# A final RMS norm moved into the output eviction of a two-layer transformer trunk

### What does this kernel compute?

```python
def rms_norm(x, g):
    xf = x.astype(jnp.float32)
    y = xf * lax.rsqrt(jnp.mean(xf * xf, axis=-1, keepdims=True) + EPS)
    return (y * g.astype(jnp.float32)).astype(x.dtype)
...
        gate, up = jnp.split(h2 @ w_ffn_in[l], 2, axis=-1)
        x = x + g2 * ((jax.nn.silu(gate) * up) @ w_ffn_out[l])
...
    y_prompt = rms_norm(xp, final_g)
...
    y_sample = rms_norm(xs, final_g)
```

### What does the change do?

The final norm is done in another order. X is multiplied by the gain in place, on VectorE, as soon as it has been squared (`gained`). The squares are summed by token: matmuls with a 128-token block of squares as the weights and one column of ones as the moving operand leave each token's sum on its own partition (`stat_tok`), the root is taken of one to four such columns (`root_tok`, RTOK), and the transposes read X itself (`out_turn`). The root is the per-partition scale of the eviction (`ev_out` on both engines), into six output slots YB that lie where XNB lay. The last tile is worked on as two stretches of 256 tokens for blocks 6 and 7, and the turns of 128 tokens are put between the groups of matmuls. The product and the transposes of this end rotate over four PSUM banks instead of five, since a fourth bank holds sums.

```diff
+    RTOK = sb("RTOK", [128, 12], F32)
...
-    XNB = HY[:, :, :].rearrange("p k n -> p (k n)").bitcast(F32).rearrange("p (i n) -> p i n", i=12)
+    YB = HY[:, :, :].rearrange("p k n -> p (k n)").bitcast(F32).rearrange("p (i n) -> p i n", i=6)
...
+
+    STRETCH = ((0, 512), (512, 1024), (1024, 1280), (1280, 1536))
+    NF = ("nf",)
+    NF_BANK = (6, 7, 5, 4)
...
-        def next_bank():
+        def stat_tok(m, t):
+
+            e.wait_ge(*act_sq.at((NF, t, m)))
+            parts = [(t, 0, 4)] if t < 2 else [(2, 0, 2), (3, 2, 4)] if m < 6 else [(t, 0, 2)]
+            for s, b0, b1 in parts:
+                key = ("stat", NF, s)
+                if m == 0:
+                    for w in psum.take(key, NF_BANK[s]):
+                        e.wait_ge(*w)
+                for b in range(b0, b1):
+                    ins = e.matmul(PS[:, NF_BANK[s], b - b0:b - b0 + 1], SQB[state["sq"] % 4][:, b * 128:(b + 1) * 128], ONES[:, 0:1],
+                                   start=(m == 0 and b == b0), stop=(m == 7 and b == b1 - 1))
+            state["sq"] += 1
+            if m < 7:
+                ins.then_inc(*pe_sq.up((NF, t, m)))
+            else:
+                ins.then_inc(*psum.fill(("stat", NF, t)))
+
+        def next_bank(n=5):
             state["fb"] += 1
-            return state["fb"] % 5
+            return state["fb"] % n
...
-        def out_transposes(t, cc):
+        def out_turn(c):
+            s = min(c // 4, 2) if c < 10 else 3
             for half in range(2):
-                bk = next_bank()
-                key = ("yT", t, cc, half)
+                bk = next_bank(4)
+                key = ("yT", c, half)
                 for w in psum.take(key, bk):
                     e.wait_ge(*w)
-                e.wait_ge(*dve_xn.at((t, half * 4 + 3)))
-                for kk in range(4):
-                    ins = e.transpose(PS[:, bk, kk * 128:(kk + 1) * 128],
-                                      XNB[:, xn_slot(t, half * 4 + kk), cc * 128:(cc + 1) * 128], IDF[:])
+                for k in range(4 * half, 4 * half + 4):
+                    e.wait_ge(*dve_xn.at((k, min(s, 2) if k < 6 else s)))
+                    ins = e.transpose(PS[:, bk, (k % 4) * 128:(k % 4 + 1) * 128], X[:, k, c * 128:(c + 1) * 128], IDF[:])
...
-                banks = [next_bank() for t in range(NT)]
+                banks = [next_bank(5 if l == 0 else 4) for t in range(NT)]
...
+                            if l == 0:
+                                stat(tag, m - 1, t)
+                            else:
+                                stat_tok(m - 1, t)
...
+        turns = {(6, 1): (0, 1), (7, 1): (2, 3), (6, 2): (4, 5), (7, 2): (6,), (6, 3): (7,), (7, 3): (8, 9)}
+        for s, (lo, hi) in enumerate(STRETCH):
+            for m in (6, 7):
+                bk = next_bank(4)
+                for w in psum.take(("fo", 1, m, s), bk):
                     e.wait_ge(*w)
                 for part, (kb, nk) in enumerate(FO_PARTS):
-                    pk = ("fo", l, 3, part)
+                    pk = ("fo", 1, 3, part)
                     e.wait_ge(*ring_in[slot_of[pk]].at(pk))
                     for k in range(nk):
-                        ins = e.matmul(PS[:, bk, :], ring(pk)[:, k, m % 2 * 128:m % 2 * 128 + 128],
-                                       ACTB[:, kb + k, tile(t)], start=(kb + k == 0), stop=(kb + k == NFF - 1))
-                    if part < 2 and (m, t) == FO_LAST[-1]:
-                        ins.then_inc(*pe_piece.up(pk))
+                        ins = e.matmul(PS[:, bk, 0:hi - lo], ring(pk)[:, k, m % 2 * 128:m % 2 * 128 + 128],
+                                       ACTB[:, kb + k, lo:hi], start=(kb + k == 0), stop=(kb + k == NFF - 1))
                     if part == 1:
-                        for (m1, t1) in late:
-                            stat(tag, m1, t1)
-                        late = [(m, t)]
-                ins.then_inc(*psum.fill(("fo", l, m, t)))
-                piece_end[pk] = ("fo", l, m, t)
-                if l == 1 and (m, t) == (6, 2):
-                    for cc in range(4):
-                        out_transposes(0, cc)
-        out_transposes(1, 0)
-        stat(("nf",), 7, 2)
-        for cc in range(1, 4):
-            out_transposes(1, cc)
-        for cc in range(4):
-            out_transposes(2, cc)
+                        for (m1, s1) in late:
+                            stat_tok(m1, s1)
+                        late = [(m, s)]
+                ins.then_inc(*psum.fill(("fo", 1, m, s)))
+                for c in turns.get((m, s), ()):
+                    out_turn(c)
+        stat_tok(7, 3)
+        out_turn(10)
+        out_turn(11)
...
-            e.activation(out=SQB[n % 4], in_=X[:, m, tile(t)], func=AF.Square).then_inc(*act_sq.up((tag, t, m)))
+            lo, hi = STRETCH[t] if tag == NF and m >= 6 else (t * 512, t * 512 + 512)
+            e.activation(out=SQB[n % 4][:, 0:hi - lo], in_=X[:, m, lo:hi], func=AF.Square).then_inc(*act_sq.up((tag, t, m)))
...
-        def ev_out(t, cc):
-            key = ("yT", t, cc, 1)
-            c = 4 * t + cc
-            e.wait_ge(*psum.full(key))
-            if stg_user[cc % 2] is not None:
-                e.wait_ge(*stg_out[cc % 2].at(stg_user[cc % 2]))
-            stg_user[cc % 2] = ("y", c)
-            e.activation(out=STG[:, cc % 2, 512:1024], in_=PS[:, psum.bank(key), :], func=AF.Copy).then_inc(*psum.empty(key))
+        def root_tok(s):
+
+            cs = slice(STRETCH[s][0] // 128, STRETCH[s][1] // 128)
+            e.wait_ge(*psum.full(("stat", NF, s)))
+            e.activation(out=RTOK[:, cs], in_=PS[:, NF_BANK[s], 0:cs.stop - cs.start], func=AF.Ln, scale=1.0 / D,
+                         bias=EPSB[:]).then_inc(*psum.empty(("stat", NF, s)))
+            e.wait_ge(*psum.emptied(("stat", NF, s)))
+            e.activation(out=RTOK[:, cs], in_=RTOK[:, cs], func=AF.Exp, scale=-0.5).then_inc(*act_rstd.up((NF, s)))
+
+        def ev_out(c):
+            key = ("yT", c, 1)
+            if c >= 6:
+                e.wait_ge(*y_out[c - 6].at(c - 6))
+            e.wait_ge(*act_rstd.now())
+            e.wait_ge(*psum.full(key))
+            e.activation(out=YB[:, c % 6, 512:1024], in_=PS[:, psum.bank(key), :], func=AF.Copy,
+                         scale=RTOK[:, c:c + 1]).then_inc(*psum.empty(key))
...
+        for s in range(4):
+            for m in (6, 7):
+                sq(NF, m, s)
+                if s > 0 and m == 6 and s < 3:
+                    root_tok(s - 1)
+                for c in {(6, 1): (0, 1), (7, 1): (2, 3), (6, 2): (4, 5), (7, 2): (6,), (6, 3): (7,)}.get((m, s), ()):
+                    ev_out(c)
+                if (m, s) == (6, 3):
+                    root_tok(2)
+        ev_out(8)
+        ev_out(9)
+        root_tok(3)
+        ev_out(10)
+        ev_out(11)
...
-        def last_norm(t, ks):
-            e.wait_ge(*act_rstd.at((("nf",), t)))
-            for k in ks:
-                if t * 8 + k >= 12:
-                    t0, k0 = divmod(t * 8 + k - 12, 8)
-                    e.wait_ge(*psum.full(("yT", t0, 3, k0 // 4)))
-                e.scalar_tensor_tensor(out=XNB[:, xn_slot(t, k), :], in0=X[:, k, tile(t)], scalar=SVT[:, 48 + k:49 + k],
-                                       in1=rstd(("nf",), t), op0=ALU.mult, op1=ALU.mult).then_inc(*dve_xn.up((t, k)))
-
-        def ev_out(t, cc):
-            key = ("yT", t, cc, 0)
-            c = 4 * t + cc
-            e.wait_ge(*psum.full(key))
-            e.wait_ge(*stg_out[cc % 2].at(("y", c - 2) if c >= 2 else ("ktok", 1, 1, 2 + c)))
-            e.tensor_copy(out=STG[:, cc % 2, 0:512], in_=PS[:, psum.bank(key), :]).then_inc(*psum.empty(key))
+        def gained(m, t):
+
+            lo, hi = STRETCH[t] if m >= 6 else (t * 512, t * 512 + 512)
+            e.wait_ge(*act_sq.at((NF, t, m)))
+            e.tensor_scalar(out=X[:, m, lo:hi], in0=X[:, m, lo:hi], scalar1=SVT[:, 48 + m:49 + m], scalar2=None,
+                            op0=ALU.mult).then_inc(*dve_xn.up((m, t)))
+
+        def ev_out(c):
+            key = ("yT", c, 0)
+            if c >= 6:
+                e.wait_ge(*y_out[c - 6].at(c - 6))
+            e.wait_ge(*act_rstd.at((NF, min(c // 4, 2) if c < 10 else 3)))
+            e.wait_ge(*psum.full(key))
+            e.tensor_scalar(out=YB[:, c % 6, 0:512], in0=PS[:, psum.bank(key), :], scalar1=RTOK[:, c:c + 1], scalar2=None,
+                            op0=ALU.mult).then_inc(*psum.empty(key))
...
+        def resid_last(m, s):
+            key = ("fo", 1, m, s)
+            lo, hi = STRETCH[s]
+            e.wait_ge(*psum.full(key))
+            e.scalar_tensor_tensor(out=X[:, m, lo:hi], in0=PS[:, psum.bank(key), 0:hi - lo], scalar=modap(1, 5, m, min(s, 1)),
+                                   in1=X[:, m, lo:hi], op0=ALU.mult, op1=ALU.add).then_inc(*psum.empty(key))
...
-            for n, (m, t) in enumerate(FO_LAST):
-                resid(("fo", l, m, t), l, 5, m, t)
...
-            ev_out(2, cc)
```

(97 more changed lines are left out.)

### What does the profiler show before the change?

One profiled execution on the slowest core, in us unless ns is written; L12 is line 12 of the kernel. 1 busy time (PEld: TensorE's weight loads), 2 busy tenths in 40 slices (PEclk: granted clock), 3 DMA queues, 4 the chain that ended last, 5 costly groups with the idle time before them and its releaser, 6 DMA issues.

```text
span 1472.2 us, 23401 instructions; the slowest of 8 cores (1460.1 to 1472.2 us)
## 1 busy us (share of the span) xinstructions
PE 1316.2 (89%) x7794; PEld 669.6 (45%) x7794; DVE 565.3 (38%) x1057; ACT 574.0 (39%) x848; POOL 89.4 (6%) x179
## 2 busy tenths in 40 slices
PE   1658988888999999999997998788999999999996
PEld 1434444555444444444443444445444444444445
DVE  1134785664651222221114487464561211111125
ACT  1336447778461111111126555878472111111112
POOL 3010000000001111100000000000000000000000
PEclk9658999899999999999999999999999999999997
DMA  9480423435055766643223232000033222332214
GB/s 164 130 122 30 73 44 62 69 59 84 4 87 87 123 106 116 114 78 55 43 40 50 66 65 44 15 2 2 1 58 58 52 46 47 58 54 40 40 25 172
DMA packets 34160, 95.15 MB, mean 65 GB/s; under 512 B 7680, under 2 KB 10880, under 8 KB 34048
## 3 DMA queue, kind: packets, MB, share of 16 engines
q0 software_dynamic: 24784, 74.82, 30.9%
q1 hardware_dynamic: 9264, 18.83, 4.1%
HBM read 157.96 MB, written 10.49 MB: 114 GB/s over the span
## 4 chain that ended last, share of the span: by engine, by line
PE 72%; DVE 9%; ACT 7%; issue 7%; DMA 5%; SPq 1%; DVEq 0%; ACTq 0%; POOLq 0%
PE PS L756 26%; PE PS L783 8%; PE PS L739 6%; PE PS L716 5%; PE PS L429 4%; PE PS L549 4%; PE PS L796 3%; PE PS L809 3%; ACT ARENA L970 3%; DMA STG<-xin 3%; PE PS L457 2%; PE PS L533 2%; PE PS L402 2%; PE PS L391 1%; PE PS L471 1%
## 5 line engine op out<-in xcount | busy, mean ns | idle before, releaser
L756 PE MATMUL PS<-HY,RING 128*128 128x512 bf16 x1728 | 378.9, 379 | 1.4 <-DVE ARENA L1376 1.4
L756 PEld LDWEIGHTS PS<-HY,RING 128*128 128x128 bf16 x1728 | 167.1, 98 | 202.8 <-issue 6.9
L980 ACT ACTIVATE XB<-PS 128x512 bf16<-128x512 f32 x132 | 70.7, 596 | 371.0 <-PE PS L756 330.5
L970 ACT ACTIVATE ARENA<-PS,NBA 128x1024 bf16<-128x1024 f32 x176 | 186.2, 1114 | 40.0 <-PE PS L534 38.5
L1376 DVE TENSOR_TENSOR ARENA<-PS,XB 128x512 bf16<-128x512 f32 x132 | 84.4, 684 | 224.9 <-PE PS L756 167.0
L852 ACT ACTIVATE SQ<-X 128x512 bf16<-128x512 f32 x120 | 72.9, 626 | 249.3 <-DVE X L1369 248.8
L1369 DVE SCALAR_TENSOR_TENSOR X<-PS,MOD,X 128x512 f32<-128x512 f32 x96 | 72.0, 750 | 217.0 <-PE PS L796 149.7
L549 PE MATMUL PS<-ARENA 128*128 128x129 bf16 x1408 | 124.8, 230 | 24.5 <-DVE TMPF L1326 23.5
L429 PE MATMUL PS<-HY,RING 128*128 128x512 bf16 x576 | 135.5, 385 | 6.5 <-DVE TMPF L1193 5.5
L783 PE MATMUL PS<-ARENA,RING 128*128 128x512 bf16 x576 | 127.9, 379 | 0.7 <-DVE ARENA L1376 0.7
L549 PEld LDWEIGHTS PS<-ARENA 128*128 128x128 bf16 x1408 | 86.9, 102 | 75.0 <-issue 71.9
(11 more groups left out here) (150 smaller groups left out, 1277.8 us busy)
## 6 DMA issues: line engine op xcount, KB each, us to landing
RING<-w_ffn_in POOLq DMA_DIRECT2D x44, 512.0 KB, 6.4
RING<-w_ada POOLq DMA_DIRECT2D x24, 512.0 KB, 9.2
STG<-w_ada POOLq DMA_DIRECT2D x24, 512.0 KB, 6.2
RING<-w_in POOLq DMA_DIRECT2D x18, 512.0 KB, 8.1
RING<-w_ffn_out POOLq DMA_DIRECT2D x16, 512.0 KB, 6.1
STG<-xin SPq DMA_DIRECT2D x12, 512.0 KB, 4.2
yout<-STG SPq DMA_DIRECT2D x12, 512.0 KB, 2.9
RING<-w_out POOLq DMA_DIRECT2D x8, 512.0 KB, 7.7
```

The source lines that it names most:

```text
L756: ins = e.matmul(PS[:, base + t, :], slot[:, k, jj * 128:jj * 128 + 128], HY[:, k, tile(t)], start=(k == 0), stop=(k == 7))
L970: e.activation(out=EB[:, eb:eb + 2, :], in_=PS[:, sbk:sbk + 2, :], func=AF.Exp, scale=0.125, bias=NBA[:, U["nb"]:U["nb"] + 1]).then_inc(*p ...
```

### How fast was the old version?

| What | Value |
|---|---|
| time, median of 3 executions | 1473.02 us (lowest 1472.63) |
| profiled execution, its own time | 1473.72 us |
| span of its slowest core (core 1), shown here | 1472.2 us |
| spans of the eight cores | 1460.1 to 1472.2 us |
| busy share: TensorE, VectorE, ScalarE | 89%, 38%, 39% |
| start of the product's blocks 6 and 7 | 1406.37 us |
| TensorE busy, 1410 to 1425 us | 15.00 of 15 us, granted clock 1.00 |
| TensorE busy, 1425 to 1440 us | 11.98 of 15 us, granted clock 0.77 |
| TensorE busy, 1440 to 1450 us | 6.94 of 10 us, granted clock 0.83 |
| TensorE busy, 1460 to 1465 us | 3.39 of 5 us, granted clock 0.50 |

### Did it help?

Run time went down by 0.67%.

The changed kernel takes 1462.11 us (median of 4 executions, 1460.75 to 1463.86), the kernel before 1472.83 us on the same chip (median of 4; one of them, 1569.68 us, fell into a slow state, and the median of the other three is 1472.63 us). The ratio is 0.9933, with a 95% interval of 0.9913 to 0.9954: faster by some 10.5 us, or 0.7%. The profiled execution took 1460.83 us itself, and the span of its slowest core (core 0) is 1459.3 us.

What follows compares the result with a forecast made beforehand. TensorE's work was taken to bound the end: 45.3 us from 1406.4 to 1451.7, then evictions and stores to about 1457.3 against 1472.2. About 15 us off the measured 1473.0 gave 1458.0 us, between 1452.0 and 1466.0.

Steps and rivals of the forecast that it cites:

- the place: The last 66 us, from the start of blocks 6 and 7 of the last product (1406.4 us) to the span's end.
- the mechanism: At the end, 24 normalising operations leave the serial loop TensorE waits on; gain early, root at eviction; about 15 us go.
- More output slots: Follow-up rival at the end: slots were the gain; four in the kernel before give 6 us or more; no chance given.
- TensorE's clock: Follow-up theory at the end: lost clock itself is worth about half the gain, 4 to 6 us; no chance given.
- The step that was mis-sized: From blocks 6 and 7 on, TensorE runs nearly without gaps: 45.3 us of work, to 1451.7 us.
- Its prices: TensorE's work at the end: 22 matmuls 4.91 us, 24 transposes 3.33 us, four narrow sum matmuls 0.23 us.
- The way it could have ended slower: Four banks stall TensorE at five hand-overs between its first six blocks: 22 us lost, 1480 us; over 2% slower 0.015.
- The end behind TensorE: After TensorE's work: one or two evictions at 0.69 us, about 1 us queueing, 3.1 us to span's end; about 1457.3.
- the 1 us of queueing: Behind TensorE's work at the end, stores queue for about 1 us.

### Why the forecast held, and which term of it was mis-sized

The forecast was 1458.0 us (1452 to 1466), 15 us faster; measured were 1462.1 us, some 10.5 us faster. The direction, the place and the mechanism were right, and the gain was forecast some 4 us too large. Three of these lie in the end of the program, from the start of the last product's blocks 6 and 7: forecast as 50.9 us, it took 53.9 us. The whole program also gained 1 us less than its end did.

*The main cause.* The kernel before formed x times gain times root on VectorE, eight tiles in 5.39 us, after a token's sum and root were known and before anything could be transposed; residuals queued behind these products, and squares, sums and the next root behind the residuals. The change multiplies by the gain while the product is still running and puts the root into the eviction, so that the transposes need no root. That is what brought the time: with the products alone put back behind the root, and the slots, the narrow sums and the split last tile left as the change has them, the end of the program took 64.2 us, against 53.9 us with the change and 65.5 us before. So 10.3 of the 11.6 us that the end got shorter are lost when this one step is undone. That isn't a share that adds up with others: with ScalarE's roots also taken earlier, the late products took the end from 48.4 to 59.9 us, 11.5 us more, but still 5.6 us less than before the change.

The Trainium skill, "VectorE: DVE Perf Modes", section "The perf-mode tier table", has a multiplication of a 32-bit tensor in SBUF by a scalar run at twice the rate of an operation on two tensors. The trace agrees by what added columns cost: 256 more cost the gain product 133 ns (349 and 482 ns), and a residual, which reads two tensors, 267 ns (484 and 751 ns). Whole instructions differ less: 482 ns against 746 ns of the old product with gain and root. The cheaper product by itself isn't the main gain: put back behind the root at the new price, the products still cost 10.3 us. The gain product and the residual in the changed kernel, and the old product in the kernel before (mean ns behind the comma):

```profile
L1223 DVE TENSOR_SCALAR X<-X,SVT 128x256 f32<-128x256 f32 x4 | 1.4, 349 | 1.1 <-ACT SQ L890 1.1
L1423 DVE SCALAR_TENSOR_TENSOR X<-PS,MOD,X 128x512 f32<-128x512 f32 x4 | 3.0, 751 | 16.1 <-PE PS L853 16.1
L1423 DVE SCALAR_TENSOR_TENSOR X<-PS,MOD,X 128x256 f32<-128x256 f32 x4 | 1.9, 484 | 8.0 <-PE PS L853 8.0
...
L1173 DVE SCALAR_TENSOR_TENSOR HY<-X,SVT,TMPF 128x512 f32<-128x512 f32 x24 | 16.3, 746 | 6.1 <-ACT TMPF L860 6.1
```

*The rivals.* More output slots: the kernel before with four of them took 64.3 us for its end, 1.2 us less, although no eviction waited for a store any longer; the changed kernel with two slots took 55.0 us, 1.1 us more. TensorE's clock: its granted share rose from 0.83 to 0.97 with the change, and 6.4 of the 11.3 us by which its stretch got shorter were busy time. Yet the kernel before, with its clock held at 0.97 by matmuls that nothing reads, still took 65.3 us; TensorE then waited for VectorE, or VectorE for stores. The higher clock came with the shorter waits and wasn't worth anything alone in the kernel before. The higher clock and more slots weren't tried together there, and the split of the last tile, the narrow sums and the earlier places of the turns weren't taken out one by one: what each is worth isn't shown.

*The step that was mis-sized.* The forecast said that TensorE would run nearly without gaps, and took its 45.3 us of work for the length of its stretch. In the trace TensorE took 49.8 us from the first matmul of blocks 6 and 7 to its last transpose. The work itself came out smaller than forecast, 41.6 us in the run with the roots moved ahead, where the clock was full throughout: a transpose at full clock takes 0.11 us, not 0.14 (a price read from a stretch with a clock of 0.81), and the four one-column matmuls of a sum 0.08 to 0.1, not 0.23. But TensorE was idle for 6.6 us: for 2.90, 1.26, 1.04 and 1.03 us until VectorE had evicted a turn, with smaller rests; and behind the first of these waits 16 matmuls took 5.15 us in place of 3.61 on the slowest core. Together these are 8.1 us, which the forecast had put at nothing. Its prices, 3.7 us too high, hid nearly half of them, so that it came as near as it did in part by luck. The forecast asked what the transposes wait for, and not what frees the banks that they fill. The eviction now carries the root, and ScalarE's program took the root of tile 0 behind the square of the next tile, which waits for a product and a residual, and behind a table load of 1.28 us. The root of tile 1 stood behind a square likewise, which made the wait of 1.04 us. With these two roots moved ahead of those squares, and nothing else changed, the end took 48.4 us: 5.5 us less, which is the 2.90 and 1.04 us of waits and the 1.5 us of slow matmuls. That is more than the 4 us that were missing.

*The way it could have ended slower* was a loss at the five hand-overs between the first six blocks, since four banks rotate there in place of five. The matmuls that open the banks of these blocks, 288 in all, took 63.9 us with 0.7 us of idle time (for an operand, not for a bank), against 64.0 us before: no loss. Four banks did bind, but among the turns, where a bank waits for an eviction that waits for a root. The changed kernel, then the kernel before:

```profile
L802 PE MATMUL PS<-ARENA,RING 128*128 128x512 bf16 x288 | 63.9, 379 | 0.7 <-DVE ARENA L1435 0.7
...
L783 PE MATMUL PS<-ARENA,RING 128*128 128x512 bf16 x288 | 64.0, 379 | 0.0
```

*The end behind TensorE* was forecast as 5.6 us (evictions, 1 us of queueing stores, 3.1 us for the last store) and took 4.3 us: 0.8 us to the end of the last eviction and 3.5 us from there. No row stood behind the 1 us of queueing, and at most 0.4 us of it came.

### What carries over to other kernels?

A factor that is only known late (a norm's root) belongs in the last operation that touches the data, and everything before it should run on data without it; look at what queues behind the late products on the same engine, not at their cost alone. After such a move ask again what the consumer of the factor now holds, here PSUM banks, and take the factor as the first thing on its engine once its sum is whole, with its table load under other work. A lower granted clock beside long waits can be the trace of the waits: holding it up without removing them changed nothing in the kernel before (65.3 us against 65.5).

### What did the runs show of the hardware?

Matmuls with one moving column are nearly free in a row: from the start of twelve of them, each with its own 128 by 128 weights, to the start of the next product 0.31 us passed, 26 ns each, and on TensorE's chain of waits they took 0.28 us, 23 ns each. A 512-column matmul took 216 ns there (22 from 1409.09 to 1413.83 us). The Trainium skill, "TensorE: Matmul & The Clock Gate", section "Wait — 56ns, not 53.3ns?", gives a floor of about 25 ns from start to start, and the two readings lie on either side of it. The timeline of the changed kernel, and below it the chain of waits (start, length and what):

```profile
1408.78 0.44 PE L420 MATMUL PS<-ONES,SQ 128*128 128x1 bf16 x12
1409.09 4.91 PE L853 MATMUL PS<-ARENA,RING 128*128 128x512 bf16 x22
1413.83 0.24 PE L420 MATMUL PS<-ONES,SQ 128*128 128x1 bf16 x4
```

```profile
1408.94 0.28 PE PS L420 x12
```

On the slowest core of the changed kernel the clock fell once in the end. TensorE had stood for 2.90 us, and the matmuls behind it came 0.43 us apart, those of 1.2 GHz, then again 0.22 us apart; the granted clock was 0.69 from 1425 to 1430 us and 1.00 in the two stretches of 10 us behind it. Waits of 1.26 and 1.04 us left it at 1.00. The same wait does not always bring the fall: on three of the eight cores 2.86 to 2.90 us of it left the clock at 1.00 and the 16 matmuls behind it at 3.61 us. The table by stretch of the slowest core (clock third from the end):

```profile
1425.00:1430.00 5.00, 5.00 (x20) 1.94 (x20) 0.33 (x1) 0.16 (x1) 0.00 (x0) 0.69 0.53 210
1430.00:1440.00 10.00, 7.86 (x69) 6.33 (x67) 4.03 (x7) 3.18 (x8) 0.00 (x0) 1.00 0.27 107
1440.00:1450.00 10.00, 9.59 (x93) 8.87 (x94) 3.99 (x9) 2.99 (x8) 0.00 (x0) 1.00 0.51 201
```
